# A first feature block that sums its squares from token rows and takes its chunks in another order

## The diff under test

The order of the five chunks is turned: the three `con` chunks come first. The sums of squares no longer come from the token columns that are split: the tokens are loaded a second time as rows, 15 tiles of up to 128 tokens by 1024 features into five buffers, and ScalarE and VectorE take turns at squaring and summing a tile in one instruction. GpSimd's additions of squares and TensorE's sums over the partitions in this stage go. The products C, H and Z of a chunk follow each other, and those of the first chunk are interleaved by halves of k. C is multiplied by H at once, and GpSimd scales that product, and the copy of Z, by the roots later. The gains have a semaphore of their own, apart from taps and past.

```diff
...
-U_CHUNKS = [("rest", 0, REST // 2), ("rest", REST // 2, REST)] + [("con", c, c + 384) for c in range(0, CON, 384)]
+U_CHUNKS = [("con", c, c + 384) for c in range(0, CON, 384)] + [("rest", 0, REST // 2), ("rest", REST // 2, REST)]
...
-            units += [(4 * f + g, ("CH"[g], f, c)) for c in range(NU) for g in (GATE_C, GATE_H)]
-        else:
-            units += [(4 * f + g, ("CH"[g], f, c)) for g in (GATE_C, GATE_H) for c in range(NU)]
+            for c in range(NU):
+                units += [(g, ("CH"[g], 0, c)) for g in (GATE_C, GATE_H)]
+                if c < NCON:
+                    units += [(GATE_Z, ("Z", 0, c))]
+            units += [(GATE_Z, ("Z", 0, NCON))] + [(GATE_B, ("B", 0, c)) for c in range(NH)]
+            continue
+        units += [(4 * f + g, ("CH"[g], f, c)) for g in (GATE_C, GATE_H) for c in range(NU)]
         units += [(4 * f + g, ("ZB"[g - 2], f, c)) for g in (GATE_Z, GATE_B) for c in range(NH)]
...
+ROWS = 5
+ROW_TILES = [(c, x, min(P, last - first - P * x)) for c, (_, first, last) in enumerate(U_CHUNKS) for x in range(3)]
...
+        rows = [at(f"x_rows{b}", [P, D], zone - 4 * 6 * CHUNK - ROOTS_ON + 4 * D * b) for b in range(2)]
+        rows += [at(f"x_rows{2 + b}", [P, D], zone + 4 * (TOK + 2 * (CON + PREFIX)) + 4 * D * b) for b in range(ROWS - 2)]
+        ssq = at("x_sums", [P, 3 * NU], zone - 4 * 6 * CHUNK - ROOTS_ON + 8 * D)
...
+            if i < NU:
+                return ssq[:, 3 * i:3 * i + 3]
...
+            def load_rows(t):
+                m = ROW_TILES[t][2]
+                if t >= ROWS:
+                    sp.wait_ge(s_ssq[(t - ROWS) % 2], (t - ROWS) // 2 + 1)
+                sp.dma_start(rows[t % ROWS][0:m, :], ins["x_rows"][t, 0:m, :]).then_inc(s_rows[t % ROWS], 16)
+
             load_raw(0)
             for k in range(0, KT, 2):
                 load_x(0, slice(k, k + 2), s_x0[k // 2])
-            load_raw(1)
-            for c in range(1, NU):
-                load_x(c, slice(0, KT), s_x[c])
-            for i in range(2, SLAB_V[1] + RAW + 3):
+                if k == 2:
+                    load_raw(1)
+            load_raw(2)
+            load_x(1, slice(0, KT), s_x[1])
+            for t in range(0, 3):
+                load_rows(t)
+            load_x(2, slice(0, KT), s_x[2])
+            for t in range(3, 6):
+                load_rows(t)
+            load_x(3, slice(0, KT), s_x[3])
+            for t in range(6, 9):
+                load_rows(t)
+            load_x(4, slice(0, KT), s_x[4])
+            load_raw(3)
+            for t in range(9, 15):
+                load_rows(t)
+            load_raw(4)
+            for i in range(5, SLAB_V[1] + RAW + 3):
...
-                    pe.wait_ge(*norm_used(i - 2))
+                pe.wait_ge(*norm_used(i - 2))
...
+                if i < NU:
+                    if i >= 2:
+                        pe.wait_ge(*norm_used(i - 2))
+                    for x in range(3):
+                        m = ROW_TILES[3 * i + x][2]
+                        last = nc.tensor.matmul(rstd(i)[:, P * x:P * x + m], roots[0:m, i % 2, 0, x:x + 1].to_broadcast([m, P]),
+                                                ident[0:m, 0:m], start=True, stop=True)
+                    last.then_inc(s_spread, 1)
+                    return
...
-            def x_sum(c):
-                norm_sum(norm_before_a(c), total[c % 2], U_CHUNKS[c][2] - U_CHUNKS[c][1], s_xadd, (KT - 1) * (c + 1))
...
-                    for c in range(NU):
-                        one(GATE_C, c, U_CHUNKS, "C")
-                        if c > 0:
-                            x_spread(c - 1)
-                        one(GATE_H, c, U_CHUNKS, "H")
-                        x_sum(c)
+                    first_chunk()
+                    one(GATE_Z, 0, H_CHUNKS, "Z")
+                    for c in range(1, NU):
+                        one(GATE_C, c, U_CHUNKS, "C", {3: lambda: x_spread(0), 4: lambda: x_spread(2)}.get(c))
+                        one(GATE_H, c, U_CHUNKS, "H", {3: lambda: x_spread(1)}.get(c))
+                        if c < NCON:
+                            one(GATE_Z, c, H_CHUNKS, "Z")
+                    one(GATE_Z, NCON, H_CHUNKS, "Z", lambda: x_spread(3))
+                    for c in range(NH):
+                        one(GATE_B, c, H_CHUNKS, "B", (lambda: x_spread(4)) if c == 0 else None)
                 else:
                     for g in (GATE_C, GATE_H):
                         together(g, U_CHUNKS, "CH"[g])
                     for g in (GATE_Z, GATE_B):
                         together(g, H_CHUNKS, "ZB"[g - 2])
-                    return
-                for g in (GATE_Z, GATE_B):
-                    for c in range(NH):
-                        one(g, c, H_CHUNKS, "ZB"[g - 2])
-                        if f == 0 and g == GATE_Z and c == 0:
-                            x_spread(NU - 1)
...
+            def first_chunk():
+
+                part, first, last = U_CHUNKS[0]
+                for ks in (range(0, KT // 2), range(KT // 2, KT)):
+                    for g in (GATE_C, GATE_H):
+                        if ks[0] == 0:
+                            pe.wait_ge(s_wlo, g + 1)
+                        for k in ks:
+                            if g == GATE_C:
+                                pe.wait_ge(s_xlo, k + 1)
+                            out = bank(("CH"[g], 0, 0))[:, 0:last - first]
+                            hi, lo = tok_hi[part][:, k, first:last], tok_lo[part][:, k, first:last]
+                            nc.tensor.matmul(out, w_hi[g][:, k, :], hi, start=(k == 0), stop=False)
+                            nc.tensor.matmul(out, w_hi[g][:, k, :], lo, start=False, stop=False)
+                            done = nc.tensor.matmul(out, w_lo[g][:, k, :], hi, start=False, stop=(k == KT - 1))
+                        if ks[-1] == KT - 1:
+                            done.then_inc(s_acc, 1)
...
-                act.wait_ge(s_nsum, i + 1)
+                if i < NU:
+                    for b in range(2):
+                        act.wait_ge(s_ssq[b], len(range(b, 3 * i + 3, 2)))
+                    if i == 0:
+                        act.wait_ge(s_eps, 1)
+                else:
+                    act.wait_ge(s_nsum, i - NU + 1)
...
-                if k == 0:
-                    dst = total[c % 2]
-                    if c >= 2:
-                        act.wait_ge(s_nsum, norm_before_a(c - 2) + 1)
-                else:
-                    dst = x_squares[(n - 1) % 4]
-                    if n > 4:
-                        act.wait_ge(s_xadd, n - 4)
-                nc.scalar.activation(dst[:, 0:last - first], x, ACT.Square).then_inc(s_xsq, 1)
...
+            def row_squares(t):
+                m = ROW_TILES[t][2]
+                act.wait_ge(s_rows[t % ROWS], 16 * (t // ROWS + 1))
+                act.wait_ge(s_one, 1)
+                x = rows[t % ROWS][0:m, :]
+                nc.scalar.activation(x, x, ACT.Square, accum_out=ssq[0:m, t:t + 1]).then_inc(s_ssq[0], 1)
...
-                    act.wait_ge(s_vec, 48)
+                    act.wait_ge(s_cr, NU)
+                    act.wait_ge(s_vec, 32)
...
-                act.wait_ge(*freed(("Z", f, c)))
+                if f == 0:
+                    act.wait_ge(s_zscaled, c + 1)
+                else:
+                    act.wait_ge(*freed(("Z", f, c)))
...
-                act.dma_start(dst[:], ins[name]).then_inc(s_vec, 16)
+                act.dma_start(dst[:], ins[name]).then_inc(s_gainl if name == "gains" else s_vec, 16)
             hi(0)
-            act.wait_ge(s_vec, 48)
-            for c in range(NU):
-                for k in range(KT):
-                    x_hi(c, k)
-                    if c == 0 and k == 5:
-                        hi(1)
-                if c == 3:
-                    hi(2)
-                if c >= 1:
-                    copy_c(0, c - 1)
-                    if c == 1:
-                        act.wait_ge(s_eps, 1)
-                    part, first, last = U_CHUNKS[c - 1]
-                    root(norm_before_a(c - 1), last - first)
-            copy_c(0, NU - 1)
-            part, first, last = U_CHUNKS[NU - 1]
-            root(norm_before_a(NU - 1), last - first)
+            act.wait_ge(s_gainl, 16)
+            for k in range(KT):
+                x_hi(0, k)
+                if k == 3:
+                    hi(1)
+            hi(2)
+            for k in range(KT):
+                x_hi(1, k)
+            copy_c(0, 0)
+            row_squares(0)
+            row_squares(2)
+            for k in range(KT):
+                x_hi(2, k)
+            copy_c(0, 1)
+            x_norm_root(0)
+            row_squares(4)
+            for k in range(KT):
+                x_hi(3, k)
+            copy_c(0, 2)
+            row_squares(6)
+            row_squares(8)
+            x_norm_root(1)
+            for k in range(KT):
+                x_hi(4, k)
+            copy_c(0, 3)
+            row_squares(10)
+            x_norm_root(2)
```

(184 more changed lines are left out.)

## The program it belongs to

```python
def conv_layer(x, past, g_pre, w_in, w_conv, w_out, g_post):
    T = x.shape[1]
    h = rms_norm(x, g_pre)
    b_gate, c_gate, u_in, z = jnp.split(h @ w_in, 4, axis=-1)
    u = c_gate * u_in
    up = jnp.concatenate([past.astype(u.dtype), u], axis=1)
    y = b_gate * causal_short_conv(up, w_conv, T)
    out = (y * jax.nn.silu(z)) @ w_out
    return x + rms_norm(out, g_post), up[:, -(CONV_W - 1):]
```

## Where the time went without the edit

| | |
|---|---|
| median of 3 runs | 1080.71 us (1078.7 to 1082.33) |
| the profiled execution's own time | 1080.17 us |
| its span (slowest core, core 1) | 1078.3 us |
| spans of the 8 cores | 1064.4 to 1078.3 us |
| TensorE matmul busy | 1012.3 us (94%) |
| VectorE, ScalarE, GpSimd busy | 462.8, 345.4, 301.0 us |

### One profiled run, no edit

How to read it: one execution, slowest core, us unless ns; L and a number is a source line. 1 busy time by engine, 2 the same in 40 slices (tenths; PEclk the granted TensorE clock), 3 DMA queues, 4 the chain that set the end, 5 groups by cost and what they waited for, 6 DMA issues and landing times.

```text
span 1078.3 us, 16106 instructions; the slowest of 8 cores (1064.4 to 1078.3 us)
## 1 busy us (share of the span) xinstructions
PE 1012.3 (94%) x6536; PEld 987.3 (92%) x6536; DVE 462.8 (43%) x800; ACT 345.4 (32%) x629; POOL 301.0 (28%) x294
## 2 busy tenths in 40 slices
PE   4989999999999999999999989988889999999994
PEld 4879999999999999999999889988789999988893
DVE  6874032031220311303203557779866662454433
ACT  6732111021111201111103365645663331226652
POOL 4653213123031121221312104436464432100101
PEclk9999999999999999999999989998999999999997
DMA  8403105012011030210303653443458763792141
GB/s 247 130 20 89 46 20 144 1 59 67 20 59 47 20 105 1 79 46 20 105 1 110 191 176 100 155 156 110 143 165 228 198 199 116 227 303 75 49 115 63
DMA packets 49498, 113.41 MB, mean 105 GB/s; under 512 B 5744, under 2 KB 30448, under 8 KB 48624
## 3 DMA queue, kind: packets, MB, share of 16 engines
q1 hardware_dynamic: 45024, 101.90, 31.1%
q10 hardware_dynamic: 4400, 10.47, 3.9%
HBM read 98.32 MB, written 18.61 MB: 108 GB/s over the span
## 4 chain that ended last, share of the span: by engine, by line
PE 70%; DVE 9%; DMA 6%; issue 5%; ACT 5%; POOL 3%; SPq 2%; DVEq 0%; ACTq 0%; POOLq 0%
PE acc L604 15%; PE acc L608 15%; PE acc L606 15%; PE acc L586 6%; PE acc L587 6%; PE acc L588 6%; DVE w_lo L1250 2%; ACT w_hi L895 2%; DVE con_lo L1272 2%; DMA con_raw<-scratch_y 2%; DMA scratch_q<-rot 2%; PE mixed L857 1%; DMA w_raw<-slabs 1%; PE mixed L860 1%; DVE total L1346 1%
## 5 line engine op out<-in xcount | busy, mean ns | idle before, releaser
L586 PE MATMUL acc<-rest_hi,w_hi 128*128 128x258 f32 (+5 forms) x528 | 165.8, 314 | 31.8 <-DVE rest_lo L1272 13.8
L604 PE MATMUL acc<-con_hi,w_hi 128*128 128x384 f32 x672 | 190.1, 337 | 0.0
L608 PE MATMUL acc<-con_hi,w_lo 128*128 128x384 f32 x672 | 189.9, 336 | 0.0
L606 PE MATMUL acc<-con_lo,w_hi 128*128 128x384 f32 x672 | 189.9, 336 | 0.0
L1250 DVE TENSOR_TENSOR w_lo<-w_raw,w_hi 128x1024 fp32r<-128x1024 f32 x116 | 158.0, 1370 | 69.5 <-ACT w_hi L895 69.3
L895 ACT ACTIVATE w_hi<-w_raw 128x1024 fp32r<-128x1024 f32 x116 | 122.1, 1055 | 186.6 <-PE acc L608 79.9
L587 PE MATMUL acc<-rest_lo,w_hi 128*128 128x258 f32 (+5 forms) x528 | 161.5, 306 | 0.0
L588 PE MATMUL acc<-rest_hi,w_lo 128*128 128x258 f32 (+5 forms) x528 | 161.3, 305 | 0.0
L586 PEld LDWEIGHTS acc<-rest_hi,w_hi 128*128 128x128 f32 x528 | 105.8, 200 | 37.0 <-issue 17.5
L1305 DVE TENSOR_TENSOR u<-u,acc 128x384 f32<-128x384 f32 (+1 forms) x40 | 20.1, 531 | 249.0 <-PE acc L608 246.5
L606 PEld LDWEIGHTS acc<-con_lo,w_hi 128*128 128x128 f32 x672 | 123.0, 188 | 0.0
(11 more groups left out here) (179 smaller groups left out, 1476.1 us busy)
## 6 DMA issues: line engine op xcount, KB each, us to landing
w_raw<-slabs SPq DMA_DIRECT2D x116, 512.0 KB, 4.5
mask<-masks SPq DMA_DIRECT2D x16, 320.0 KB, 2.9
con_raw<-x_t SPq DMA_DIRECT2D x3, 1536.0 KB, 20.9
x_sb<-x_t SPq DMA_DIRECT2D x3, 1536.0 KB, 7.9
out_moved<-cache ACTq DMA_DIRECT2D x8, 511.8 KB, 5.5
scratch_y<-conv SPq DMA_DIRECT2D x21, 192.0 KB, 4.5
scratch_q<-rot SPq DMA_DIRECT2D x48, 64.5 KB, 4.5
q_stage<-scratch_q SPq DMA_DIRECT2D x3, 1032.0 KB, 6.9
```

Of the source, the lines that this page charges most:

```text
L586: nc.tensor.matmul(out, w_hi[b][:, k, :], hi[:, k, :], start=(k == 0), stop=False)
L604: nc.tensor.matmul(out, w_hi[b][:, k, :], hi[:, k, :], start=(k == 0), stop=False)
L606: nc.tensor.matmul(out, w_hi[b][:, k, :], lo[:, k, :], start=False, stop=False)
L608: last = nc.tensor.matmul(out, w_lo[b][:, k, :], hi[:, k, :], start=False, stop=(k == KT - 1))
```

## On the chip

Run time went down by 1.0%.

| | before | after |
|---|---|---|
| median of the runs | 1080.34 us | 1067.67 us |
| ratio after / before, 95% interval | | 0.9897 [0.9868, 0.9927] |
| span of the slowest core (core 1 in both) | 1078.3 us | 1064.0 us |
| end of the first feature block, core 1 | 109.04 us | 98.23 us |
| the same, mean of the 8 cores | 108.7 us | 97.5 us |

The end of the block is read from each core's timeline of TensorE, as the start of the first matmul of the next block (109.04 in the earlier trace rows). The kernel after is 12.7 us faster by the medians; 11.2 us of that show in the first block, as the mean of the cores.

What follows compares the result with a forecast made beforehand. VectorE's slow splits were taken to bound the first block; start 10, products 68, spreads 4, slow matmuls 6 and waits 7 end it near 95 instead of 109 us. With 13 us off, it predicted 1068 us, 1059 to 1077.

Steps and rivals of the forecast that it cites:

- The block was bounded by VectorE's splits, and some 22 us of it were lost: First feature block, 97 us long: VectorE feeds the splits too slowly for TensorE, losing some 22 us.
- The low parts get faster without GpSimd beside them: VectorE's splits in the first block: low parts, 1.26 us each before, get faster without GpSimd's additions; no size given.
- Z behind C and H gives a chunk 12 us of matmuls against its splits: TensorE, first block: with Z a chunk carries about 12 us of matmuls; C and H alone need about 8.
- The second load of 7.5 MB fits where the queues stood idle: Transfers: rows add 7.5 MB, about 25 us at 300 GB/s; most fits, as queues stood idle from 40 us on.
- Start near 10 us: First feature block: its matmuls start near 10 us, the first term of the sum for the block's end.
- Seven row squares on VectorE at 1.2 us: VectorE, first block: the change adds seven row squares, an estimated 1.2 us each.
- About 6 us for slow matmuls at the start: TensorE, start of the first block: slow matmuls add about 6 us to the block's end.
- 7 us for waits on splits and late roots: TensorE, first block: waits on splits and on roots that come late on VectorE add 7 us.
- The block ends near 95 us: First feature block: the summed terms put its end near 95 us instead of 109; 13 us were taken off.
- 68 of products: TensorE, first block: products as much as 400 matmuls of 384 columns, at 0.17 us apart, take 68 us.
- 4 for spreads: TensorE, first block: spreads of the norm add 4 us to the block's end.
- The strongest way to the other side: First block: late row buffers and last roots make TensorE stand some 20 us; about 1088 us; chance of slower 0.09.

## Looking back

### Why the time fell by 12.7 us, as forecast

**The main cause is that GpSimd no longer adds squares beside VectorE's splits.** In the kernel before, a low part of 384 columns took 1262 ns on VectorE while GpSimd added column squares; after the change the same instruction takes 614 ns. With those additions taken out of the kernel before, and nothing else changed (with them go ScalarE's waits for them, and the norm then has the squares of one feature tile of eight only), the low parts took 694 ns and the kernel 1064.99 us (ratio to before 0.9878, interval 0.9831 to 0.9926), as much as with the whole change (0.9897, 0.9868 to 0.9927). With 35 additions of that size put back on memory that nobody reads, the changed kernel lost 9.5 of the 11.2 us that its first block had gained (low parts 1236 ns, ratio 1.0008, 0.9924 to 1.0092).

The timelines of VectorE and of GpSimd in the kernel before show it in the first chunk (336 columns), at its very first splits:

```profile
11.18 0.57 DVE L1272 SCALAR_TENSOR_TENSOR rest_lo<-rest_raw,gains,rest_hi 128x336 fp32r<-128x336 f32 x1 [2.92 <-ACT total L920]
11.97 5.76 DVE L1272 SCALAR_TENSOR_TENSOR rest_lo<-rest_raw,gains,rest_hi 128x336 fp32r<-128x336 f32 x5 [0.22 <-ACT squares L920]
```

```profile
11.95 2.03 POOL L1682 TENSOR_TENSOR total<-total,squares 128x336 f32<-128x336 f32 x2 [1.39 <-ACT squares L920]
```

The first low part, ahead of the first addition, takes 0.57 us; the next five, with additions beside them, 1.15 each. ScalarE's high parts of 384 columns, in the same stretch, take 604 ns before and 605 after: ScalarE does not suffer. The row of before:

```profile
L910 ACT ACTIVATE con_hi<-con_raw,gains 128x384 fp32r<-128x384 f32 x24 | 14.5, 604 | 0.0
```

The Trainium skill, page "SBUF — State Buffer", section "Who interferes with whom", states that a VectorE instruction with two SBUF inputs contends with a GpSimd instruction that reads SBUF. The same section of that page of the Trainium skill states that ScalarE never waits on another engine in this way. These traces agree with both: the low part reads two tensors from SBUF and doubles (1262 against 614 ns) beside an addition that reads SBUF, and ScalarE's high part keeps its time.

Point by point:

- *The block was bounded by VectorE's splits, and some 22 us of it were lost.* Right in kind: with the additions alone taken out, the block of the kernel before ends at 93.4 us instead of 108.7, means of the cores, which gives back 15.3 of these 22 us.
- *The low parts get faster without GpSimd beside them.* Right, as above; this one step, for which the prediction gave no size, carries the result.
- *Z behind C and H gives a chunk 12 us of matmuls against its splits.* True as a description, but worth little once the splits are fast: with Z moved back the block ended 4 us later and the kernel took 1069.50 us (0.9921, 0.9882 to 0.9960), which the intervals do not tell from the change.
- *The second load of 7.5 MB fits where the queues stood idle.* Right: the transfers ran at about 300 GB/s until 50 us, and TensorE waited for none of them behind its first matmul.
- *Start near 10 us.* Right: the first matmul comes at 9.8 us as the mean of the cores (9.34 on core 1), against 11.1 before. On core 1 ScalarE's first high part no longer waits for the transfers of the taps and the past; before, it started with their end at 10.08 us.
- *Seven row squares on VectorE at 1.2 us.* 1.216 measured.
- *About 6 us for slow matmuls at the start.* The size was near, the place was wrong. At the start 15 matmuls come 0.35 us apart in the mean where 0.17 is the later pace, which loses 2.6 us. Another 4.3 us are lost on core 1 behind the waits for roots. Behind the longest, of 3.6 us, the granted clock reads 0.71 from 60 to 70 us, and matmuls of 336 columns come 0.28 us apart, 1.2 GHz, until 65.8 us, and 0.15 after that. Behind the last wait, of 2.0 to 2.1 us on every core, matmuls are slow on cores 1, 3 and 6 and not on the other five, which so lose about 2 us.
- *7 us for waits on splits and late roots.* 7.7 us, but none for splits: all of it for roots. With the slow matmuls behind them the late roots cost about 12 us on core 1 (10 where the last wait leaves the clock up), not the few that this step implied.
- *The block ends near 95 us* (10 to the start, 68 of products, 4 for spreads, 6 for slow matmuls, 7 for waits). This step missed by 3 us: 98.23 on core 1, 96.2 to 99.0 over the cores. On core 1 slow matmuls and waits took 14.6 us in place of 13, products and spreads 74.3 in place of 72, and the start 0.7 less. The forecast time still came out, 1068 against 1067.67, because the rest of the kernel was shorter too: on core 1 the span fell by 14.3 us and the block's end by 10.8. That difference of 3.5 us was not forecast, and no run here explains it, so a part of the agreement is luck; as the mean of the cores it is 1.7 us (12.9 and 11.2), less than the kernel before differs from run to run.

The strongest way to the other side was told as late row buffers, late roots and a TensorE that stands 20 us. Of it the late roots came, at 10 to 12 us in place of 20; a wait of TensorE for the last chunks or for the weights queued behind them does not show in this block. The late roots also say where the rest of the change went: taking the additions away ended the block at 93.4 us, and the full change, whose first matmul comes 1.5 us earlier (9.8 against 11.2, means of the cores) and which has no waits for the tokens' splits behind it, at 97.5. With two of the roots finished earlier on VectorE the changed kernel ended the block at 93.2 us (time ratio 0.9858, 0.9822 to 0.9893). So these two late roots took back some 4 us in the block; in the time the intervals do not separate the two. Whether rows have a value of their own beyond clearing GpSimd stays open.

### What to carry to other kernels

Look at the mean time of one instruction, not only at who waits for whom: an engine that is late may be slow because another runs beside it. Here 35 additions on GpSimd doubled the splits on VectorE, and no wait of VectorE for a split, or of TensorE, named GpSimd; an instruction's shortest duration in the trace beside its median (0.56 against 1.20 us for low parts of 336 columns in the kernel before) showed it. When sums move off a path, place the short steps that still depend on them ahead of long work on the same engine: four late roots of three numbers each cost TensorE 7.7 us of waiting and, on core 1, 4.3 us of slow matmuls behind it.

### What the runs showed of the hardware

VectorE's time lost to GpSimd is counted as VectorE's busy time: the 24 low parts of 384 columns show 28.7 us busy and 0.0 idle ahead of them in the kernel before, 13.2 us busy after. Row squares, whose two inputs are one tile, took 1.22 us in the change, and 1.38 in the mean with the additions put back. A step on three numbers per partition is held up as well: with two roots moved earlier, one took 0.94 us (core 3) where 0.16 is usual, while GpSimd scaled from 58.40 to 60.39 us:

```profile
55.91 0.16 DVE L1352 SCALAR_TENSOR_TENSOR roots<-roots 128x3 f32<-128x3 f32 x1
...
59.47 0.94 DVE L1352 SCALAR_TENSOR_TENSOR roots<-roots 128x3 f32<-128x3 f32 x1
```
